# Layer 0 of a two-layer trunk reordered: norm on two engines, modulation steps spread, the scan's tail folded in, semaphores cleared one block later

## The edit

- Scopes no longer clear their semaphores in a block of their own; the next stage's GpSimd clears them, and one last block clears the rest.
- The activated conditioning vector is made once, in the first norm, and kept.
- The first norm scales its tiles by the inverse root before the modulation vector is there, on VectorE alone; then four tiles get gain and shift on VectorE and four on ScalarE (in layer 1: two and six), and the high and low halves are cut from the sum. The modulation's weight tiles are multiplied between the sums of squares.
- The projection splits its first weights without waiting for small inputs, applies SiLU to z as it evicts it, and makes the step sizes later.
- The scan multiplies one modulation tile after each of eight odd steps, adds the skip term and gates each chunk inside the loop, and changes its banks, its load order and the form of two small operations. The last scaling of the scan's output moves into the attention's VectorE loop.

```diff
         self.stack.close()
-        if exc[0] is None and self.sems:
-            with self.nc.Block() as block:
-                @block.gpsimd
-                def _(pool):
-                    for s in self.sems:
-                        pool.sem_clear(s)
+        Scope.ended.append(self)
+
+    @staticmethod
+    def clear_ended(pool):
+
+        for scope in Scope.ended:
+            for s in scope.sems:
+                pool.sem_clear(s)
+            scope.sem_stack.close()
+        Scope.ended.clear()
...
-        if n == 0:
+        if n == 0 and self.with_silu:
             pe.wait_ge(self.silu_done, 1)
...
+    shift, pairs, own = SH1, KT // 2, (1, 3, 5)
+    first = x_from is not None
+    lead, on_dve = (KT, (1, 3, 5, 7)) if first else (3, (3, 6))
+    early = {0: (0,), 1: (1,), 2: (2,), 3: range(3, KT)} if first else {}
...
+                for k in range(KT + 1):
+                    if k < KT and k not in on_dve:
+                        act.wait_ge(scaled, k + 1)
                         for a, b, c in RANGES:
-                            act.activation(h[:, k % 4, a:b], h[:, k % 4, a:b], ACT.Copy,
-                                           scale=gains[:, l, which, k, c:c + 1]).then_inc(gained, 1)
-                        act.wait_ge(gained, k + 1)
-                    for a, b, c in RANGES:
-                        act.activation(h_hi[:, k, a:b], h[:, k % 4, a:b], ACT.Identity,
-                                       bias=mod(mods, l, shift, k, c)).then_inc(hi_done, 1)
-                for i in range(1 if own_mods else 0, len(groups)):
+                            act.activation(v(k)[:, a:b], v(k)[:, a:b], ACT.Identity, bias=mod(mods, l, shift, k, c),
+                                           scale=gains[:, l, 0, k, c:c + 1]).then_inc(on_act_done, 1)
+                    if k >= 1:
+                        shifted(act, k - 1)
+                        act.activation(h_hi[:, k - 1, :], v(k - 1), ACT.Copy).then_inc(hi_done, 1)
...
                                   start=(m == 0), stop=(m == pairs - 1)).then_inc(summed, 1)
-                for i in range(len(groups)):
+                    for n in early.get(m, ()):
+                        ada.multiply(pe, n)
+                if first:
+                    pe.wait_ge(ident_in, 16)
+                    ada.turn(pe, 0)
...
-                pool.wait_ge(inverted, NB)
-                for k in range(1, KT, 2):
-                    if k >= 5:
-                        pool.wait_ge(lo_done, 2 * (k - 3))
-                    pool.tensor_tensor(h[:, k % 4, :], x_t[:, k, :], inv[:, :], ALU.mult).then_inc(scaled_too, 1)
+                Scope.clear_ended(pool)
...
+                def scale(k):
+                    if k < KT:
+                        dve.tensor_tensor(v(k), x_t[:, k, :], inv[:, :], ALU.mult).then_inc(scaled, 1)
+
+                def add_shift(k):
+                    if k in on_dve:
+                        dve.wait_ge(scaled, k + 1)
+                        for a, b, c in RANGES:
+                            dve.tensor_scalar(v(k)[:, a:b], v(k)[:, a:b], gains[:, l, 0, k, c:c + 1],
+                                              mod(mods, l, shift, k, c), ALU.mult, ALU.add).then_inc(on_dve_done, 1)
+
                 def low(k):
-                    dve.wait_ge(hi_done, 2 * (k + 1))
-                    for a, b, c in RANGES:
-                        dve.scalar_tensor_tensor(h_lo[:, k, a:b], h[:, k % 4, a:b], mod(mods, l, shift, k, c),
-                                                 h_hi[:, k, a:b].bitcast(F32), ALU.add, ALU.subtract).then_inc(lo_done, 1)
-
-                if own_mods:
+                    dve.wait_ge(hi_done, k + 1)
+                    shifted(dve, k)
+                    dve.tensor_tensor(h_lo[:, k, :], v(k), h_hi[:, k, :].bitcast(F32), ALU.subtract).then_inc(lo_done, 1)
+
+                dve.wait_ge(inverted, NB)
+                for k in range(lead):
+                    scale(k)
+                if first:
                     ada.add(dve, 0)
                     dve.wait_ge(ada.gained, 1)
-                dve.wait_ge(inverted, NB)
-                for k in range(KT + 1):
-                    if k < KT and k % 2 == 0:
-                        if k >= 4:
-                            dve.wait_ge(lo_done, 2 * (k - 3))
-                        for a, b, c in RANGES:
-                            last = dve.scalar_tensor_tensor(h[:, k % 4, a:b], x_t[:, k, a:b],
-                                                            gains[:, l, which, k, c:c + 1], inv[:, a:b],
-                                                            ALU.mult, ALU.mult)
-                        last.then_inc(scaled, 1)
-                    if k >= 1:
-                        low(k - 1)
-                for i in range(1 if own_mods else 0, len(groups)):
+                add_shift(1)
+                for k in range(KT):
+                    scale(k + lead)
+                    add_shift(k + 2)
+                    low(k)
...
-                ada.silu(act)
-                act.wait_ge(small_in, 48)
...
-                        act.activation(out_t[:, 1, n % 2 * TC:(n % 2 + 1) * TC], ps[TOK_BANKS[n % 2]][:, 0:TC], ACT.Copy)\
+                        act.activation(out_t[:, 1, n % 2 * TC:(n % 2 + 1) * TC], ps[TOK_BANKS[n % 2]][:, 0:TC],
+                                       ACT.Silu if c < Z_CHUNKS else ACT.Copy)\
                             .then_inc(k_out, 1)
                         for u in after.get((IN_TILES, n), ()):
                             read(u)
-                        if n == 4:
...
+                split_lo(0)
+                split_lo(1)
                 dve.wait_ge(small_in, 48)
                 dve.tensor_scalar(gain[:, 0:1], gain[:, 0:1], NA_D ** -0.5, None, ALU.mult).then_inc(scaled, 1)
                 dve.wait_ge(scaled, 1)
...
-                steps()
                 split_lo(IN_TILES + 2)
                 ada.add(dve, 0)
                 split_lo(IN_TILES + 3)
+                steps()
...
+        inter = (ps[6][:, 0:256], ps[2][:, 256:512])
+        ada_after = {2 * k + 1: k for k in range(KT)}
...
                 sp.dma_start(state[:, 2:4, :], d["ssd_state"]).then_inc(state_in, 16)
-                sp.dma_start(z[:, :, :], d["u0_tok"][:, :, 0:SSD_W].rearrange("t p n -> p t n")).then_inc(z_in, 16)
                 ada.load_small(sp)
                 for n in range(ada.slots):
                     ada.load(sp, n)
+                sp.dma_start(z[:, :, :], d["u0_tok"][:, :, 0:SSD_W].rearrange("t p n -> p t n")).then_inc(z_in, 16)
+                sp.wait_ge(s_done, 2)
+                sp.dma_start(d["o_ssd"], state[:, 0:2, :]).then_inc(out, 16)
                 for buffer, source, arrived in ahead:
                     sp.dma_start(buffer, source).then_inc(arrived, 16)
-                sp.wait_ge(s_done, 2)
-                sp.dma_start(d["o_ssd"], state[:, 0:2, :]).then_inc(out, 16)
                 for n in range(ada.slots, KT):
...
-                act.wait_ge(z_in, 16)
-                for c in range(NT):
-                    act.activation(z[:, c, :], z[:, c, :], ACT.Silu).then_inc(z_act, 1)
-                ada.copy(act, 0)
-                for c in range(NT):
-                    act.wait_ge(gated, c + 1)
-                    act.activation(z[:, c, :], y_tok[:, 0, c, :], ACT.Square, accum_out=ss[:, c:c + 1])\
-                        .then_inc(squared, 1)
-                act.wait_ge(squared, NT)
-                act.activation(rs[:, 0, :], ss[:, :], ACT.Sqrt, bias=eps[:, 0:1], scale=1.0 / SSD_W)\
-                    .then_inc(rooted, 1)
+                    if n - 2 in lasts:
+                        square(n - 2)
+                    if n == n_steps - 1:
+                        ada.copy(act, 0)
+                square(n_steps - 2)
+                square(n_steps - 1)
...
+                    if n in firsts:
+                        pool.tensor_tensor(y_tok[:, 0, c, :].rearrange("p (h v) -> p h v", v=SSD_P),
+                                           x_tok[:, c, :].rearrange("p (h v) -> p h v", v=SSD_P),
+                                           bcast(skip, SSD_P), ALU.mult).then_inc(skipped, 1)
...
+                    pe.wait_ge(sm_done, min(n + 2, n_steps))
                     for q in range(SSD_G):
                         rows = slice(q * SSD_P, (q + 1) * SSD_P)
-                        last = pe.matmul(ps[6 + q][:, 0:256], q_t[rows, c * P:(c + 1) * P],
+                        last = pe.matmul(inter[q], q_t[rows, c * P:(c + 1) * P],
...
+                    if n in ada_after:
+                        ada.multiply(pe, ada_after[n])
                 pe.wait_ge(decay_done, n_steps)
-                for n in range(KT):
-                    ada.multiply(pe, n)
...
-                    for q in range(SSD_G):
-                        rows = slice(q * SSD_P, (q + 1) * SSD_P)
-                        e = e3[rows, n % 2, 2 * SSD_H + q * HG:2 * SSD_H + (q + 1) * HG]
```

(106 more changed lines are left out.)

120 lines of the change are left out of this document (58 added, 62 removed).

## The program it belongs to

```python
mods = silu(cvec) @ w_ada[l] + b_ada[l]
sh1, sc1, g1, sh2, sc2, g2 = split(mods, 6)
h = rms(x, norm_w[l, 0]) * (1.0 + sc1) + sh1
u = h @ w_in                          # z, x, B, C, dt of the scan; q, k, v of the attention
y, states = bidirectional_scan(...)   # chunks, forwards and backwards
y = y + d_skip * x_h
y_a = rms(y * silu(z), ssd_norm_w)
y_b = neighbourhood_attention(...)
x = x + g1 * (concat(y_a, y_b) @ w_out)
x = x + g2 * conv_ffn(rms(x, norm_w[l, 1]) * (1.0 + sc2) + sh2)
```

## The kernel as it stood

| what | value |
|---|---|
| time, median of 3 | 3662.36 us (3656.41 to 3670.08) |
| profiled execution | 3664.27 us, span 3662.4 us |
| busy: TensorE, VectorE, ScalarE, GpSimd | 3244.4, 1856.2, 1378.0, 561.2 us |
| 60 to 80 us (norm) | TensorE 0.00, VectorE 18.12, ScalarE 12.40 us busy of 20 |
| 480 to 580 us (scan), each 20 us | TensorE 16.84 to 18.90, VectorE 10.68 to 16.11, GpSimd 10.14 to 12.54 us busy |
| 600 to 620 us (after the scan's last step) | TensorE 11.85, VectorE 9.54 us busy, granted clock 0.50 |
| 620 to 640 us | TensorE 0.26, VectorE 6.80 us busy |
| 660 to 840 us (attention), each 20 us | ScalarE 14.43 to 16.30, VectorE 7.94 to 9.20 us busy |

### Its profile

How to read it: one execution, slowest core, us unless ns; L and a number is a source line. 1 busy time by engine, 2 the same in 40 slices (tenths; PEclk the granted TensorE clock), 3 DMA queues, 4 the chain that set the end, 5 groups by cost and what they waited for, 6 DMA issues and landing times. The chain is left out here.

```text
span 3662.4 us, 56707 instructions
## 1 busy us (share of the span) xinstructions
PE 3244.4 (89%) x22776; PEld 2967.8 (81%) x22776; DVE 1856.2 (51%) x3073; ACT 1378.0 (38%) x2322; POOL 561.2 (15%) x462
## 2 busy tenths in 40 slices
PE   2999885888769999999859997999977599999998
PEld 0998652668669999999829997777776599999998
DVE  3322065443477777743342300677743777777433
ACT  3343112773343333332142611555532433333322
POOL 1001253000132222100010001111100322221000
PEclk7999896998879999999969999999979799999999
DMA  4114412102112222254453422222121122222653
GB/s 187 57 58 174 179 73 77 25 2 93 69 54 73 73 73 73 93 193 145 140 232 122 146 82 79 100 95 95 57 102 71 54 73 73 73 73 78 206 167 128
DMA packets 139589, 367.69 MB, mean 100 GB/s; under 512 B 23169, under 2 KB 74369, under 8 KB 129985
## 3 DMA queue, kind: packets, MB, share of 16 engines
q1 hardware_dynamic: 131168, 336.93, 26.8%
q0 software_dynamic: 8160, 27.14, 2.1%
HBM read 283.67 MB, written 80.35 MB: 99 GB/s over the span
## 5 line engine op out<-in xcount | busy, mean ns | idle before, releaser
L83 PE MATMUL ffn__pair<-hf__acts,ffn__w_hi 128*128 128x288 f32 x2464 | 727.1, 295 | 114.0 <-DVE ffn__w_lo L807 114.0
L85 PE MATMUL ffn__pair<-hf__acts,ffn__w_hi 128*128 128x288 f32 x2464 | 729.1, 296 | 0.0
L84 PE MATMUL ffn__pair<-hf__acts,ffn__w_lo 128*128 128x288 f32 x2464 | 727.5, 295 | 0.0
L83 PEld LDWEIGHTS ffn__pair<-hf__acts,ffn__w_hi 128*128 128x128 f32 x2464 | 464.2, 188 | 115.2 <-DVE ffn__w_lo L807 115.2
L84 PEld LDWEIGHTS ffn__pair<-hf__acts,ffn__w_lo 128*128 128x128 f32 x2464 | 464.3, 188 | 0.0
L85 PEld LDWEIGHTS ffn__pair<-hf__acts,ffn__w_hi 128*128 128x128 f32 x2464 | 464.1, 188 | 0.0
L83 PE MATMUL ffn__pair<-hf__acts 128*128 128x384 f32 x1056 | 354.7, 336 | 10.1 <-DVE hf__acts L854 10.1
L84 PE MATMUL ffn__pair<-hf__acts 128*128 128x384 f32 x1056 | 354.4, 336 | 0.0
L85 PE MATMUL ffn__pair<-hf__acts 128*128 128x384 f32 x1056 | 354.3, 336 | 0.0
L840 DVE SCALAR_TENSOR_TENSOR all__x_t<-all__x_t 128x127 f32<-128x127 f32 x352 | 271.2, 812 | 29.3 <-ACT all__x_t L709 29.2
L826 DVE TENSOR_TENSOR all__x_t<-ffn__pair,all__x_t 128x576 f32<-128x576 f32 x308 | 228.4, 753 | 95.4 <-PE ffn__pair L85 90.1
(11 more groups left out here) (367 smaller groups left out, 6823.7 us busy)
## 6 DMA issues: line engine op xcount, KB each, us to landing
hf__raw<-w_down SPq DMA_DIRECT2D x100, 512.0 KB, 3.7
ffn_g<-all__x_t SPq DMA_DIRECT2D x44, 576.0 KB, 3.2
ffn__raw_odd<-ffn_g SPq DMA_DIRECT2D x132, 192.0 KB, 3.7
hf__raw<-w_up SPq DMA_DIRECT2D x44, 512.0 KB, 4.8
in__ada_w<-w_ada SPq DMA_DIRECT2D x16, 1024.0 KB, 5.1
n1a__ada_w<-w_ada SPq DMA_DIRECT2D x16, 1024.0 KB, 9.2
hm__raw<-w_t SPq DMA_DIRECT2D x27, 512.0 KB, 4.3
ffn__raw_odd<-w_up SPq DMA_DIRECT2D x22, 512.0 KB, 4.8
```

The costliest lines, as they stand in the source:

```text
L83: pe.matmul(out, w_hi, v_lo, start=first, stop=False)
L84: pe.matmul(out, w_lo, v_hi, start=False, stop=False)
L85: return pe.matmul(out, w_hi, v_hi, start=False, stop=last)
```

## Timing with the edit

Run time went down by 3.1%.

The changed kernel takes 3549.52 us (median, 3545.63 to 3553.95) against 3659.39 us before (median of four executions; the median of the first three was 3662.36): a ratio of 0.9694, with a 95% interval of 0.9675 to 0.9712, so 110 us less. The profiled execution has a span of 3543.6 us against 3662.4 us.

What follows compares the result with a forecast made beforehand. The prediction took TensorE, the scan's busiest engine, to bound its steps. Savings of 22 (layer 0's norm), net 18 (tail less steps), 6 (scan's start), 25 (seams) and 8 (layer 1's norm) sum to 79, so 3583; predicted 3585 us, range 3555 to 3620.

Steps and rivals of the forecast that it cites:

- layer 0's norm: First norm, before the projection: less VectorE work and no wait for small loads start the projection 22 us sooner.
- layer 1's norm: Norm of layer 1: losing the same wait for small loads and GpSimd's part saves 8 us.
- the scan's start: Start of the scan: losing its wait for small loads behind the load of z saves an estimated 6 us.
- the seams: Changes between stages: without clear blocks, 1.5 to 2 us off about twelve and 1 us at six nested scopes, 25 us.
- the scan's steps: The scan's loop: modulation tiles (15 us in all) on TensorE, gates and one more sum on VectorE cost 17 us.
- three smaller ones: Layer 0's norm (22 us), the tail behind the scan (35 us) and the scan's start (6 us), all savings.
- one came out 5.3 us worse: The projection, from its first product to its last token tile: a change of 0 us was predicted.
- The tail: VectorE's work after the scan's last step, 595.1 to 632.5 us: most of it goes, saving 35 us.
- The strongest way to a slower time: Scan steps growing 5 us each: 90 us back against 79 saved, 3673 us; slower had chance 0.02.

## Afterwards

### Why the direction was right and the time came out lower

The prediction named the direction and nearly all the places: 3585 us, between 3555 and 3620. The kernel took 3549.5 us, 35 us less and under the range. The measured gain of 110 us (119 in the profiled spans) is idle time of TensorE removed, not work removed, as its busy time fell by 9 us only: 39.5 us behind the scan's last step, 28.5 us in layer 0's norm, 26.5 us in layer 1's norm, 11.2 us at the scan's start, and about 27 us for all the clears of semaphores at the seams between stages, some of which lies in the numbers just named. Two terms were far off, the scan's steps by 20 us and layer 1's norm by 18.5; three smaller ones, each partly a seam that was counted elsewhere, came out 4.5 to 6.5 us better, and one came out 5.3 us worse.

**The scan's steps: the step that failed.** The prediction took TensorE for the bound of the 18 scan steps and let them grow by 17 us for eight modulation tiles (15 us), gates and sums. They shrank by 3.3 us, from 132.9 to 129.6 us: 20 us on this term. Two things were wrong. The tiles' 1.9 us each came from a row in which TensorE ran at half its clock and waited for loads; among the steps a tile takes 1.06 us, and it lengthens a step from 6.72 to 7.04 us only, since TensorE would otherwise wait there for VectorE to update the state. With all eight tiles put back behind the last step the steps got 1.3 us shorter, and the kernel 21 us slower. And no price was put on one small edit, the decay of the state in one VectorE operation on 128 partitions in place of two on 64. The kernel before with this edit alone (and the half matmuls that feed it) ran its steps in 118.3 us instead of 132.9 and was 14.7 us faster. The changed kernel without it ran them in 158.7 us, in two profiles alike, and was 19 us slower. TensorE's next step waits for the updated state, so this operation is on the chain: in the kernel before, the edit took it from 1.00 to 0.55 us and the undisturbed step from 7.22 to 6.77 us. The rest goes with the granted clock, which rose with the edit in both pairs of kernels, from 0.90 to 0.97 and from 0.79 to 0.94. The Trainium skill (TensorE: Matmul & The Clock Gate, "HAM oscillation — how this bites in real kernels") describes a loop in which the wait for a load between short groups of matmuls lets the clock drop again and again. These traces agree in part: the clock falls here too in a loop of short groups, and 18 of the 29 us are more than the operation's own 11 us, but the waits are for VectorE, at most 3 us long, and the clock falls in some of the steps only.

**Layer 1's norm: the second mis-sized term.** The prediction gave it 8 us for its wait and for GpSimd's part together; it gave 26.5 us, about 3 of them at its seams (its two stretches grew by 3.3 us when the semaphores were again cleared in blocks of their own). The wait for small loads, which stand behind a 4.7 MB store, is 14.4 us: put back alone, it made the stretch to the norm's first sum that much longer. The timed totals moved by 6.6 us only, with intervals that overlap, so this size rests on the traces. A further 9.6 us lies where the prediction did not look. The stage ends with 16 MB of modulation weights, and the second half of them waits for a copy by ScalarE. Before, ScalarE came to it at 1883.3 us, 18 us after the last product, and the DMA stood still for 10 us of that; after, ScalarE was free in time. That the shorter chain on ScalarE and VectorE did this is read from the two traces and was not run apart.

**Layer 0's norm: right in kind, 6 us short.** 28.5 us against 22; the prediction's own terms add up to 20.5 (modulation at 50 us and 17 us of VectorE behind it, for 79.5, and 8 us of small loads). The chain behind the modulation was right (17.0 us of VectorE against 17 predicted), as was the loss of the wait for small loads; with the clear block, which was counted among the seams, this was 10.2 us. The modulation came at 44.3 us and not at 50. Its loads were freed at 21.7 us instead of 33.0, so that TensorE was through with it at 42.3, and VectorE's scaling of eight tiles, 10.3 us, ran beside them and ended last.

**The tail, the start, the seams: right.** The tail gave 39.5 us with its seam against 35 without one. The scan's start gave 8.3 us of its 11.2 by the wait that was put at 6; with the old order of loads and the wait put back, the first product came 7.9 us later. The clears were put at 25 us in all; cleared in blocks of their own again, the changed kernel was 27 us slower.

**What was given back: missed.** The projection became 5.3 us longer. SiLU on z falls among the Ln and Exp of the keys' norm on ScalarE, each change between them loads a function table, and TensorE waited once for 5.1 us. With a plain copy in place of the SiLU, the token part took 127.0 us instead of 131.4, and 126.1 in the kernel before. The Trainium skill (ScalarE: Activation LUTs, "What ACT_TABLE_LOAD costs") gives the load itself about 1283 ns; the trace agrees, every one took 1283 ns, and this part has seven of them where it had two.

The strongest way to a slower time, steps longer by 5 us each through shared banks, did not come about: even with the decay split, a step grew by 1.4 us in the mean.

The steps' times are no sharper than the clock lets them be. In three kernels whose steps were not touched (with the clears, the SiLU of z or the scan's start changed) they took 137.1, 134.9 and 135.3 us instead of 129.6, at mean granted clocks of 0.88, 0.92 and 0.90 instead of 0.94; the shortest steps were the same 6.72 and 7.04 us. So the 3.3 us by which the steps shrank lie within this spread. That they did not grow by 17 us, and the 14.6 and 29.1 us of the decay, lie outside it. Left open: what sets the clock of such a loop, and so why it differed between kernels with the same steps.

### What to carry to other kernels

Ask of each step of a loop which small operation the busiest engine waits for last: a saving there counts in every step, and can count again through the clock, while work that this engine can do in its waits costs little (here 0.32 us for a tile of 1.06). Take the price of a matmul from a row at the clock that it will run at. At the start of a stage, see what a wait for small loads stands behind in the queue, and at its end, which engine must free a buffer before the loads can go on.

### What the runs showed of the hardware

- Two VectorE multiplies of 64 x 256 float32 cost the chain of a scan step 1.00 us, one of 128 x 256 cost it 0.55 us. Single ones took 0.42 us (median) on 64 partitions, and 0.55 us (median; 0.41 at best) on 128.
- With 0.6 us more of VectorE in a step of about 7 us the mean granted clock of the scan was 0.79 and not 0.94, in two runs alike; the steps grew by 29 us, of which the operations are 11.
- Clearing a stage's semaphores on GpSimd in a block of its own lengthened the next engine's wait at a seam by 2.2 us (ScalarE after the norm, 4.28 for 2.12 us) and cost 27 us in the whole program.
- The same matmuls took different times with the clock: layer 1's scans 387.5 us at a mean granted clock of 0.99, 393.8 us at 0.97 and 420.6 us at 0.90.
